# Weighted sums by token block, each product's 288 columns adjacent, in an eight-core stick-breaking attention and gated convolution kernel

## The chip, the cores and the metric

The kernel runs on the 8 cores of one Trainium2 chip. Every core computes 64 of the 512 tokens of the sequence, and no core talks to another. The time is the device time of the slowest core in microseconds (us). Engines are named as in the profile: PE is TensorE's matmuls, PEld its weight loads, DVE is VectorE, ACT ScalarE, POOL GpSimd, SP SyncE, which issues nearly all transfers.

## What is computed

The reference is a trunk of two residual layers on a sequence of 512 tokens with 2048 channels, all in float32. Layer 0 is stick-breaking attention with 16 heads of 128 channels, layer 1 a short gated convolution. Cut to what the change touches, layer 0 is:

```
xn = rmsnorm(x, g);  q, k, v, gate = split(xn @ w_in, 4)
z = q k^T * scale                      # per head, only earlier tokens are seen
log_1m = where(strict, log_sigmoid(-z), 0)
a = where(strict, exp(log_sigmoid(z) + reverse_cumsum(log_1m) - log_1m), 0)
o = a v
x = x + (o * silu(gate)) @ w_out
```

The kernel never forms v. It computes U = xn^T a (the weighted sums of the normed tokens, channels by query tokens and heads) and then o = w_v^T U per head.

## The kernel before

**Tokens.** A core owns 16 tokens of each of four blocks of 128, and in each block the two tokens ahead of them (for the convolution): `SPAN = 18` columns per block, `BLOCKS = 4`, so `Q = 72` query columns per head and `HEADS = 16`. Of the four tiles t = 0..3 of 128 key tokens, tile t is seen by the query blocks t..3, so it has `SEEN[t]` = 72, 54, 36, 18 columns per head. The weights `a_` (two halves, a rounded high part and a low rest, both fp32r) and `zm` lie tile by tile, in each tile head by head; `z_columns(t, h0, h1)` is a slice of it.

**Products.** A float32 product is made of three fp32r products (high*high, low*high, high*low; `three`), or of one fp32 product that PE issues as two passes. Splitting is done by ACT (`w_high`, `a_high`, a copy that rounds) and DVE (`w_low`, `a_low`, a subtraction).

**Weighted sums.** `weighted_x(kt)` runs for each of the 16 channel tiles kt. It issues 27 products at L1146: for t = 2, 1, 0, three kinds of product, three chunks of heads (`CHUNKS`, 6, 5 and 5 heads). Their outputs go to banks 0, 1, 2, where each head has 72 columns, of which tile t writes the last `SEEN[t]`. Tile 3, which only block 3 sees, goes with all heads to a bank of its own (`BANK_LAST`, 7) in three products of 288 columns (L1015 to L1017). Then ACT scales chunks 0 and 2 into `u` (L481), DVE chunk 1 (L723), and DVE adds bank 7 into the last 18 columns of each head (`add_last`, L731). `output_tiles(kt - 1)` (L1165, 16 heads, 32 passes) is issued behind `weighted_x(kt)`, so that the scaling of one tile lies beside the output products of the one before.

**Gates in between.** Two of four groups of gate columns are computed by `gate_half` (6 products of 512 columns, L978, into bank 6), spread between the heads of `output_tiles`; 16 halves in all, half kt + 2 in tile kt. Each half needs a weight half split by ACT (L403) and DVE (L304); the four split buffers let splitting run 4 halves ahead. When the 8 halves of a group are done, ACT applies SiLU (`gate_silu`, L487), PE transposes (`gates_transposed`, bank 7) and DVE copies (`gate_copy`). Half 8 waits for the SiLU of group 0 because it overwrites bank 6.

**Around it.** Ahead of the stage ACT and DVE make `a_` in two parts: part 0 (tiles 3, 2, 1; 1728 columns), then part 1 (tile 0; 1152 columns): `weights_exp` L463, `a_high` L469, `a_low` L709. Behind it, `y_of`, `y_high`, `y_low` multiply by the gates and split, three chunks of heads, and then the output projection of layer 0 runs (`wide`, L978, 4 groups of 8 halves of 6 products), then layer 1. Every engine executes in program order. SP issues the loads of weights in one order (`LOADS`) into 18 slots of 1 MB; a load waits until its slot's last user is done (L362).

Of the kernel before, what the change touches and what calls it, by code (L numbers as in the profile page):

```python
# [22 lines left out]
F32 = mybir.dt.float32  # L23
# [72 lines left out]
BANKS_NG = (6, 7)  # L96
BANK_U = 0
BANK_O = 3
BANK_G = 6
BANK_GT = 7  # L100
BANK_LAST = 7
BANKS_OUT0 = (0, 4, 0, 4)
# [11 lines left out]
WARM_UP = 16  # L114
GATE_TRANSPOSED = 7

# [44 lines left out]
def wait(engine, semaphore, value):  # L161

    if value > 0:
        engine.wait_ge(semaphore, value)


# [5 lines left out]
def trunk(nc, x_k, x_d, x_q, x_own, mask_in, params, w_wide, w_k, w_v, w_g, w_n, out):  # L172
    with ExitStack() as ctx:
# [93 lines left out]
        a_exp, a_hi, a_lo = sem("a_exp"), sem("a_hi"), sem("a_lo")  # L267
        u_done, u_act, u_dve, u_whole, v_done = (sem(n) for n in ("u_done", "u_act", "u_dve", "u_whole", "v_done"))
        ng_done, ng_read, ng_silu = sem("ng_done"), sem("ng_read"), sem("ng_silu")
# [53 lines left out]
        def z_columns(t, h0, h1):  # L323
            return slice(Z_AT[t] + SEEN[t] * h0, Z_AT[t] + SEEN[t] * h1)

        def part_of(part):
            return slice(*PARTS[part])

        @block.sync
        def _(sp):  # L330
# [18 lines left out]
            for n, what in enumerate(LOADS):  # L349
# [4 lines left out]
                if BEFORE[n]:  # L354
                    wait_used(LOADS[BEFORE[n][-1]])
                elif late == LATE_SLOTS + 1:
                    sp.wait_ge(o_done, len(CHUNKS))
                elif late >= 0:

                    sp.wait_ge(u_done, min(LATE_KT * (late + 1), KT))  # L360
                if n < len(LOADS) - 1:
# [32 lines left out]
        def _(act):  # L394
# [80 lines left out]

            def u_scale(kt, c):

                columns, width = columns_of(c)
                act.wait_ge(u_done, kt + 1)
                wait(act, v_done, kt - 1)  # L480
                nc.scalar.activation(u[:, kt % 2, columns], ps[:, BANK_U + c, 0:width], ACT.Copy,  # L481
                                     scale=prm[:, G_AT + kt:G_AT + kt + 1]).then_inc(u_act, 1)

# [59 lines left out]
            for kt in range(KT):  # L543

                w_high(HALVES * W_GATE + SPLITS + kt)
# [68 lines left out]
        def _(dve):  # L614
# [92 lines left out]
            def a_low(part):  # L707
                dve.wait_ge(a_hi, part + 1)
                nc.vector.tensor_tensor(a_[:, 1, part_of(part)], zm[:, part_of(part)], a_[:, 0, part_of(part)].bitcast(F32),  # L709
                                        ALU.subtract).then_inc(a_lo, 1)  # L710

# [5 lines left out]

            def u_scale(kt, c):

                columns, width = columns_of(c)  # L720
                dve.wait_ge(u_done, kt + 1)
                wait(dve, v_done, kt - 1)
                nc.vector.tensor_scalar(u[:, kt % 2, columns], ps[:, BANK_U + c, 0:width], prm[:, G_AT + kt:G_AT + kt + 1], 1.0,  # L723
                                        ALU.mult, ALU.mult).then_inc(u_dve, 1)

            def add_last(kt):

                dve.wait_ge(u_act, 2 * kt + 2)
                dve.wait_ge(u_dve, kt + 1)
                to = by_head(u[:, kt % 2, :], HEADS)[:, :, Q - SPAN:Q]  # L730
                nc.vector.scalar_tensor_tensor(to, by_head(ps[:, BANK_LAST, 0:HEADS * SPAN], HEADS), prm[:, G_AT + kt:G_AT + kt + 1], to,  # L731
                                               ALU.mult, ALU.add).then_inc(u_whole, 1)

            def gate_copy(g):
                dve.wait_ge(gate_t, g + 1)
                nc.vector.tensor_copy(gates_t[:, GROUP * g:GROUP * (g + 1), :], by_head(ps[:, BANK_GT, 0:GQ])).then_inc(gate_copied, 1)

            def y_of(c):
                dve.wait_ge(o_done, c + 1)
                dve.wait_ge(gate_copied, WIDE_GATES)  # L740
                dve.wait_ge(ng_silu, NATIVE_GATES)
                h0, h1 = CHUNKS[c]
                o = by_span(by_head(ps[:, BANK_O + c, 0:Q * (h1 - h0)], h1 - h0))
# [70 lines left out]
            for kt in range(KT):  # L814

                w_low(HALVES * W_GATE + SPLITS + kt)
                u_scale(kt, 1)
                add_last(kt)
                if kt == 8:
                    gate_copy(0)  # L820
            gate_copy(1)
            for c in range(len(CHUNKS)):
# [93 lines left out]
            for w in range(W_OUT0, W_END):  # L916
                for i in range(HALVES):
                    if w > W_OUT0 or i >= SPLITS:
                        w_low(HALVES * w + i)
# [47 lines left out]
        def _(pe):  # L967
# [123 lines left out]
            def later_sums(part):  # L1091

                pe.wait_ge(sp_lo, part + 1)
                for t in ((3, 2, 1), (0,))[part]:
                    for of, h0, h1, bank, c0 in Z_CHUNKS:
# [20 lines left out]
            def gate_half(n, m0=0, m1=3 * PART_KT):  # L1116
# [4 lines left out]
                if n == HALVES and m0 == 0:  # L1121
                    pe.wait_ge(gate_act, 1)
                wide(W_GATE + g, i, BANK_G, xqh, xql, m0, m1)

            def gates_transposed(g):
                pe.wait_ge(gate_act, g + 1)
                wait(pe, gate_copied, g)
                pe.wait_ge(u_whole, (GATE_TRANSPOSED + 2, KT)[g])
                transposes(BANK_GT, gate0, gate_t)

            def weighted_x(kt):

                wait(pe, u_act, 2 * kt)
                wait(pe, u_dve, kt)
                if kt == 0:
                    pe.wait_ge(xd_lo, TB)
                    pe.wait_ge(d_done, 2)
                    pe.wait_ge(a_lo, 1)
                for t in reversed(range(TB - 1)):
                    if kt == 0 and t == 0:  # L1140
                        pe.wait_ge(a_lo, 2)
                    xh, xl = x_tile(t, kt)
                    for product in range(3):
                        for c, (h0, h1) in enumerate(CHUNKS):
                            to = by_head(ps[:, BANK_U + c, 0:Q * (h1 - h0)], h1 - h0)[:, :, Q - SEEN[t]:Q]
                            nc.tensor.matmul(to, xl if product == 1 else xh, by_head(a_[:, int(product == 2), z_columns(t, h0, h1)], h1 - h0),  # L1146
                                             start=t == TB - 2 and product == 0, stop=t == 0 and product == 2, skip_group_check=True)

                wait(pe, u_whole, kt)
                if kt == 0:  # L1150
                    pe.wait_ge(ng_read, NATIVE_GATES)
                if kt == GATE_TRANSPOSED + 2:
                    pe.wait_ge(gate_copied, 1)
                xh, xl = x_tile(TB - 1, kt)
                last = three(ps[:, BANK_LAST, 0:HEADS * SPAN], xh, xl, *(a_[:, half, z_columns(TB - 1, 0, HEADS)] for half in range(2)), True, True)
                last.then_inc(u_done, 1)

            def output_tiles(kt):

                wait_landed(pe, ("v", kt, 0))  # L1160
                for c, (h0, h1) in enumerate(CHUNKS):
                    if c == 0:
                        pe.wait_ge(u_whole, kt + 1)
                    for h in range(h0, h1):
                        last = nc.tensor.matmul(ps[:, BANK_O + c, Q * (h - h0):Q * (h - h0 + 1)], slot(("v", kt, 0))[:, P * h:P * (h + 1)],  # L1165
                                                u[:, kt % 2, Q * h:Q * (h + 1)], start=kt == 0 and h == h0, stop=kt == KT - 1,
                                                skip_group_check=True)
                        m0, m1 = 3 * PART_KT * h // HEADS, 3 * PART_KT * (h + 1) // HEADS
                        if m1 > m0 and kt + 2 < HALVES * WIDE_GATES:
                            gate_half(kt + 2, m0, m1)  # L1170
                    if kt == KT - 1:
# [163 lines left out]
```

## Time and profile before

| | us |
|---|---|
| median of 3 runs (lowest, highest) | 645.16 (644.9, 645.36) |
| the profiled execution, its time | 645.1 |
| its span, slowest core | 643.3 |
| spans of the 8 cores | 642.1 to 643.3 |
| weighted sums and output products of attention | 228.5 to 371.5 of the span |

The time of the profiled execution is 1.8 us more than the span from its first to its last instruction. "Busy" of PE is modelled: consecutive matmuls overlap, so the distance from one start to the next, and not the duration, is what a product costs. Times inside the profile count from the start of the span.

### The profile page before, as it was taken

Reading aid. Unit: us, or ns where it says so; the run is one execution under the profiler, and the core shown is the slowest. Engines: PE = TensorE matmul, PEld = TensorE weight load, DVE = VectorE, ACT = ScalarE, POOL = GpSimd, SP = SyncE. Lnnn points to the kernel's source line nnn. Section 1 sums busy time; section 2 is a strip of 40 time slices with the busy share of each in tenths; the row PEclk is TensorE's granted clock in tenths of the full one; section 3 lists DMA queues with packets and bytes.
Section 4 is the critical chain, followed back from the end, with each engine's and each line's share of the span. In section 5 each row is a group of like instructions: output and inputs, shape, how many; then the busy total and the mean of one; then the engine's idle time right before and its main releaser. Section 6 shows DMA issues by size and latency. Waiting matters only on the chain.

```text
span 643.3 us, 10144 instructions; the slowest of 8 cores (642.1 to 643.3 us)
## 1 busy us (share of the span) xinstructions
PE 622.5 (97%) x4370; PEld 552.4 (86%) x4370; DVE 341.0 (53%) x447; ACT 295.6 (46%) x354; POOL 1.2 (0%) x9
## 2 busy tenths in 40 slices
PE   6999999999999999999999999999999999999787
PEld 5656999999999999998999965679999999999553
DVE  3788433356454252222322289973565564753997
ACT  4665325545439152222212267862534343344584
POOL 0000000000000000000000000000000000000000
PEclk8899999999999999999999999999999999999899
DMA  8999999459419833788549899999999999999990
GB/s 245 331 338 334 326 314 323 189 171 303 181 53 318 286 133 134 257 263 261 198 151 320 282 304 344 340 344 338 338 330 347 342 338 345 326 340 336 343 324 17
DMA packets 30735, 178.65 MB, mean 278 GB/s; under 512 B 3228, under 2 KB 7452, under 8 KB 10268
## 3 DMA queue, kind: packets, MB, share of 16 engines
q1 hardware_dynamic: 30320, 177.29, 82.7%
q10 hardware_dynamic: 372, 0.73, 0.5%
q8 instruction: 34, 0.56, 0.4%
q14 instruction: 9, 0.07, 0.1%
HBM read 177.48 MB, written 0.52 MB: 277 GB/s over the span
## 4 chain that ended last, share of the span: by engine, by line
PE 86%; DVE 9%; ACT 2%; DMA 1%; issue 1%; ACTq 0%; SPq 0%; DVEq 0%
PE ps L978 18%; PE ps L1189 18%; PE ps L1084 10%; PE ps L1146 9%; PE ps L1003 9%; PE ps L1065 8%; PE ps L1165 8%; DVE w_low L304 6%; PE ps L1112 2%; DMA ring<-w_wide 1%; PE ps L1100 1%; PE ps L1010 1%; PE ps L1015 0%; ACT w_high L403 0%; PE ps L1017 0%
## 5 line engine op out<-in xcount | busy, mean ns | idle before, releaser
L304 DVE TENSOR_TENSOR w_low<-ring,w_high 128x1024 fp32r<-128x1024 f32 x102 | 121.3, 1221 | 84.5 <-ACT w_high L403 84.3
L403 ACT CAST w_high<-ring 128x1024 fp32r<-128x1024 f32 x102 | 104.0, 1046 | 93.1 <-PE ps L978 50.0
L304 DVE TENSOR_TENSOR w_low<-late_ring,w_high 128x1024 fp32r<-128x1024 f32 x60 | 71.3, 1218 | 45.9 <-ACT w_high L403 45.8
L403 ACT CAST w_high<-late_ring 128x1024 fp32r<-128x1024 f32 x60 | 61.2, 1047 | 50.2 <-PE ps L1003 32.9
L1084 PE MATMUL ps<-qp,x_halves 128*128 128x288 f32 (+2 forms) x528 | 78.3, 297 | 0.0
L1165 PEld LDWEIGHTS ps<-u,ring 128*128 128x128 f32 x512 | 68.6, 191 | 3.0
L1084 PEld LDWEIGHTS ps<-qp,x_halves 128*128 128x128 f32 x528 | 69.1, 190 | 0.1
L1165 PE MATMUL ps<-u,ring 128*128 128x72 f32 x512 | 66.9, 266 | 0.0
L674 DVE SCALAR_TENSOR_TENSOR qp<-ps,prm,qp 128x360 fp32r<-128x360 f32 (+1 forms) x48 | 29.6, 618 | 63.8 <-ACT qp L430 63.7
L1146 PE MATMUL ps<-a,x_split 128*128 128x180 f32 (+5 forms) x432 | 63.3, 303 | 0.0
L1065 PE MATMUL ps<-q_scaled,ring 128*128 128x72 f32 x512 | 62.8, 271 | 0.1
L1065 PEld LDWEIGHTS ps<-q_scaled,ring 128*128 128x128 f32 x512 | 61.8, 192 | 0.4 <-issue 0.3
L1146 PEld LDWEIGHTS ps<-a,x_split 128*128 128x128 f32 x432 | 60.8, 190 | 1.3 <-ACT u L481 0.3
L430 ACT ACTIVATE qp<-ps,prm 128x360 fp32r<-128x360 f32 (+1 forms) x48 | 27.9, 582 | 72.3 <-PE ps L1065 72.3
L1189 PEld LDWEIGHTS ps<-x_gained,late_ring 128*128 128x128 f32 x512 | 59.3, 192 | 1.1
L1189 PE MATMUL ps<-x_gained,late_ring 128*128 128x72 f32 x512 | 58.8, 274 | 0.0
L1003 PE MATMUL ps<-w_high,x_split 128*128 128x512 f32 x128 | 53.2, 416 | 0.7 <-DVE w_low L304 0.7
L1003 PE MATMUL ps<-w_low,x_split 128*128 128x512 f32 x128 | 50.3, 393 | 0.0
L1189 PEld LDWEIGHTS ps<-x_gained,ring 128*128 128x128 f32 x416 | 48.4, 192 | 1.1
L1189 PE MATMUL ps<-x_gained,ring 128*128 128x72 f32 x416 | 47.9, 273 | 0.0
L978 PE MATMUL ps<-w_high,xq_high 128*72 128x512 f32 x96 | 40.9, 426 | 6.3 <-DVE w_low L304 5.2
L978 PE MATMUL ps<-w_high,xq_low 128*72 128x512 f32 x96 | 40.4, 420 | 0.0
(139 smaller groups left out, 708.8 us busy)
## 6 DMA issues: line engine op xcount, KB each, us to landing
ring<-w_wide SPq DMA_DIRECT2D x51, 1024.0 KB, 20.2
late_ring<-w_wide SPq DMA_DIRECT2D x29, 1024.0 KB, 22.6
ring<-w_k SPq DMA_DIRECT2D x16, 1024.0 KB, 14.1
ring<-w_v SPq DMA_DIRECT2D x16, 1024.0 KB, 11.1
late_ring<-w_n SPq DMA_DIRECT2D x16, 1024.0 KB, 21.7
ring<-w_n SPq DMA_DIRECT2D x13, 1024.0 KB, 20.5
ring<-w_g SPq DMA_DIRECT2D x8, 1024.0 KB, 7.8
last_a<-w_wide SPq DMA_DIRECT2D x5, 1024.0 KB, 23.8
```

Of the source, the lines that this page charges most:

```text
L304: return engine.tensor_tensor(wl[:, n % SPLITS, :], raw_part(w, i), wh[:, n % SPLITS, :].bitcast(F32), ALU.subtract)
L403: nc.scalar.copy(wh[:, n % SPLITS, :], raw_part(w, i)).then_inc(w_hi, 1)
L430: nc.scalar.activation(qp[:, kt % 2, 0, columns], ps[:, BANKS_QP[unit % 2], 0:width], ACT.Copy, scale=prm[:, G_AT + kt:G_AT + kt + 1]).the ...
L674: nc.vector.scalar_tensor_tensor(qp[:, kt % 2, 1, columns], ps[:, BANKS_QP[unit % 2], 0:width], prm[:, G_AT + kt:G_AT + kt + 1], qp[:, kt ...
L978: last = nc.tensor.matmul(ps[0:Q, bank, :], (xs_low if product == 1 else xs_high)[:, kt, :], (wl if product == 2 else wh)[:, n % SPLITS, c ...
L1003: last = nc.tensor.matmul(ps[0:2 * OWN, bank, :], xs[:, kt, :], part[:, n % SPLITS, WIDE * k:WIDE * (k + 1)], start=kt == 0 and part is wh ...
L1065: last = nc.tensor.matmul(ps[:, BANKS_QP[unit % 2], Q * (h - h0):Q * (h - h0 + 1)], slot(("k", kt, 0))[:, P * h:P * (h + 1)], q_s[:, h, :] ...
L1084: last = nc.tensor.matmul(by_head(z_bank(t, h0, h1, bank, c0), h1 - h0), x, q[:, h0:h1, Q - SEEN[t]:Q], start=kt == 0 and product == 0 and ...
L1112: last = nc.tensor.matmul(ps[:, BANKS_NG[j], Q * (i % GROUP):Q * (i % GROUP + 1)], weights[:, kt, :], xq[:, kt, :], start=kt == 0, stop=kt ...
L1146: nc.tensor.matmul(to, xl if product == 1 else xh, by_head(a_[:, int(product == 2), z_columns(t, h0, h1)], h1 - h0), start=t == TB - 2 and ...
L1165: last = nc.tensor.matmul(ps[:, BANK_O + c, Q * (h - h0):Q * (h - h0 + 1)], slot(("v", kt, 0))[:, P * h:P * (h + 1)], u[:, kt % 2, Q * h:Q ...
L1189: last = nc.tensor.matmul(ps[:, BANKS_NATIVE[stage % STAGES], Q * i:Q * (i + 1)], weights[:, kt, :], x1g[:, kt, :], start=kt == 0, stop=kt ...
```

## The change

- `a_` is written block by block: in each tile first all heads of the tile's first block, then all heads of the next, 16 * 18 = 288 adjacent columns each. `a_high` and `a_low` become one instruction per tile (three for part 0, one for part 1) that reads head by head and writes runs of 18 columns.
- `weighted_x` goes over blocks a = 3, 2, 1, 0, and for each over the tiles t = a..0 that it sees, three products each: 30 products of 288 adjacent columns into bank a. Nothing is added afterwards: `add_last` and its bank are gone.
- Each bank is scaled by one instruction of 288 columns that writes runs of 18 columns of `u`: blocks 3 and 1 on ACT, 2 and 0 on DVE, each when its own bank is done (`u_done` now counts blocks). PE's wait for the scaled banks of the tile before is now one per block.
- The outputs of the heads move from banks 3, 4, 5 to 4, 5, 7, and the transposed gates from bank 7 to bank 6. Group 0 is transposed after output tile 6, which now carries no gate half; the later halves move back by one tile (half kt + 1 in tile kt), so half 15 lies in tile 14. Half 8 waits for the copy of the transposed gates.
- One split fewer is made ahead in the stage: half 3 of the output projection is now split behind `y_high` (ACT) and `y_low` (DVE).
- Layer 1 is untouched.

```
+TILES_OF = ((3, 2, 1), (0,))
+BANKS_U = (0, 1, 2, 3)
+BANKS_O = (4, 5, 7)
+GATE_TRANSPOSED = 6
+BLOCK_OF = ((3, 1), (2, 0))
...
-                nc.scalar.copy(a_[:, 0, part_of(part)], zm[:, part_of(part)]).then_inc(a_hi, 1)
+                for t in TILES_OF[part]:
+                    nc.scalar.copy(weights_by_block(t, 0), weights_by_head(t)).then_inc(a_hi, 1)
...
+                for t in TILES_OF[part]:
+                    dve.wait_ge(a_hi, TB - t)
+                    nc.vector.tensor_tensor(weights_by_block(t, 1), weights_by_head(t), weights_by_block(t, 0).bitcast(F32),
+                                            ALU.subtract).then_inc(a_lo, 1)
...
+        def weights_by_block(t, half):
+            return a_[:, half, z_columns(t, 0, HEADS)].rearrange("p (a h n) -> p h a n", h=HEADS, a=BLOCKS - t)
+        def weights_of_block(t, half, a):
+            first = Z_AT[t] + HEADS * SPAN * (a - t)
+            return a_[:, half, first:first + HEADS * SPAN]
+        def u_block(kt, a):
+            return by_head(u[:, kt % 2, :], HEADS)[:, :, SPAN * a:SPAN * (a + 1)]
+        def wait_block(engine, kt, a):
+            engine.wait_ge(u_done, BLOCKS * kt + BLOCKS - a)
...
+def gate_behind(kt):
+    return kt + 2 if kt < GATE_TRANSPOSED else kt + 1 if kt > GATE_TRANSPOSED else None
+def split_in(kt):
+    return SPLITS + kt if kt < GATE_TRANSPOSED + 2 else SPLITS + kt - 1 if kt > GATE_TRANSPOSED + 2 else None
...
             def weighted_x(kt):
-                wait(pe, u_act, 2 * kt)
-                wait(pe, u_dve, kt)
-                for t in reversed(range(TB - 1)):
-                    for product in range(3):
-                        for c, (h0, h1) in enumerate(CHUNKS):
-                            nc.tensor.matmul(to, xl if product == 1 else xh, by_head(a_[:, int(product == 2), z_columns(t, h0, h1)], h1 - h0),
-                wait(pe, u_whole, kt)
+                for a in reversed(range(BLOCKS)):
+                    on_dve = a in BLOCK_OF[1]
+                    if kt > 0:
+                        pe.wait_ge(u_dve if on_dve else u_act, 2 * (kt - 1) + BLOCK_OF[on_dve].index(a) + 1)
+                    for t in reversed(range(a + 1)):
+                        if kt == 0 and a == BLOCKS - 1:
+                            pe.wait_ge(a_lo, TB - t)
+                        xh, xl = x_tile(t, kt)
+                        for product in range(3):
+                            last = nc.tensor.matmul(ps[:, BANKS_U[a], 0:HEADS * SPAN], xl if product == 1 else xh,
+                                                    weights_of_block(t, int(product == 2), a),
+                                                    start=t == a and product == 0, stop=t == 0 and product == 2)
+                    last.then_inc(u_done, 1)
...
 -                w_high(HALVES * W_GATE + SPLITS + kt)
-                u_scale(kt, 0)
-                u_scale(kt, 2)
-                if kt == 7:
+                if split_in(kt) is not None:
+                    w_high(HALVES * W_GATE + split_in(kt))
+                for a in BLOCK_OF[0]:
+                    u_scale(kt, a)
+                if kt == GATE_TRANSPOSED + 1:
                     gate_silu(0)
...
-                    if w > W_OUT0 or i >= SPLITS:
+                    if w > W_OUT0 or i >= SPLITS - 1:
                         w_high(HALVES * w + i)
```

## Rows read from the trace of the kernel before

**Rows 1.** The profile page, its head and part 1.
```profile
span 643.3 us, 10144 instructions; the slowest of 8 cores (642.1 to 643.3 us)
...
PE 622.5 (97%) x4370; PEld 552.4 (86%) x4370; DVE 341.0 (53%) x447; ACT 295.6 (46%) x354; POOL 1.2 (0%) x9
```

**Rows 2.** Busy time by stretch: PE, PEld, DVE, ACT, POOL, granted clock, DMA share, GB/s.
```profile
228.50:372.00 143.50, 142.39 (x1094) 137.49 (x1093) 41.57 (x57) 37.48 (x55) 0.00 (x0) 1.00 0.68 223
...
360.00:372.00 12.00, 12.00 (x101) 11.80 (x100) 4.58 (x9) 3.26 (x6) 0.00 (x0) 1.00 0.77 246
...
372.00:420.00 48.00, 47.68 (x217) 29.77 (x216) 42.81 (x46) 38.25 (x46) 0.00 (x0) 1.00 0.99 333
...
540.00:580.00 40.00, 40.00 (x293) 37.21 (x293) 22.47 (x34) 16.14 (x19) 0.00 (x0) 1.00 1.00 333
```

**Rows 3.** Timeline of PE at two passes of weighted_x, kt = 7 and kt = 15.
```profile
287.51 3.95 PE L1146 MATMUL ps<-a,x_split 128*128 128x216 f32 x27
...
291.30 0.29 PE L1015 MATMUL ps<-a,x_split 128*128 128x288 f32 x1
...
291.70 0.78 PE L1165 MATMUL ps<-u,ring 128*128 128x72 f32 x6
...
360.04 1.14 PE L1146 MATMUL ps<-a,x_split 128*128 128x216 f32 x9
...
361.01 0.47 PE L1146 MATMUL ps<-a,x_split 128*128 128x324 f32 x2
...
362.25 0.52 PE L1146 MATMUL ps<-a,x_split 128*128 128x432 f32 x2
...
363.83 0.29 PE L1015 MATMUL ps<-a,x_split 128*128 128x288 f32 x1
...
364.22 2.01 PE L1165 MATMUL ps<-u,ring 128*128 128x72 f32 x17
```

**Rows 4.** Timeline around the SiLU of gate group 0, kt = 7.
```profile
291.90 0.62 ACT L481 ACTIVATE u<-ps,prm 128x432 f32<-128x432 f32 x1 [3.14 <-PE ps L1017]
...
292.86 0.68 ACT L487 ACTIVATE gate<-ps,small 72x512 f32<-72x512 f32 x1
...
293.59 0.45 PE L978 MATMUL ps<-w_high,xq_high 128*72 128x512 f32 x1 [1.11 <-ACT gate L487]
...
293.88 0.78 PE L1165 MATMUL ps<-u,ring 128*128 128x72 f32 x6
...
294.47 0.43 PE L978 MATMUL ps<-w_high,xq_low 128*72 128x512 f32 x1
...
297.44 0.43 PE L978 MATMUL ps<-w_low,xq_high 128*72 128x512 f32 x1
...
297.96 1.05 ACT L403 CAST w_high<-ring 128x1024 fp32r<-128x1024 f32 x1 [4.42 <-PE ps L978]
```

**Rows 5.** Timeline from the end of the stage, transposes of group 1 to the output projection.
```profile
367.64 0.38 PEld L1010 LDWEIGHTS ps<-ident,gate 72*128 72x128 f32 x4
367.75 0.42 PE L1010 MATMUL ps<-ident,gate 72*128 72x72 f32 x4
...
371.54 0.43 PE L978 MATMUL ps<-w_high,y_high 128*72 128x512 f32 x1
...
373.98 3.07 ACT L403 CAST w_high<-late_ring 128x1024 fp32r<-128x1024 f32 x3
...
375.06 4.63 DVE L304 TENSOR_TENSOR w_low<-late_ring,w_high 128x1024 fp32r<-128x1024 f32 x4 [0.42 <-ACT w_high L403]
```

**Rows 6.** The chain that ended last, 351 to 392: start, us, what.
```profile
351.34 3.78 PE ps L1146 x27
...
360.20 3.79 PE ps L1146 x27
...
364.38 3.52 PE ps L1165 x32
...
371.74 16.69 PE ps L978 x72
```

**Rows 7.** Timeline of ACT, DVE and PE ahead of the first pass.
```profile
224.28 1.63 ACT L469 CAST a<-z_masked 128x1728 fp32r<-128x1728 f32 x1
225.82 1.16 ACT L463 ACTIVATE z_masked<-z_masked 128x1152 f32<-128x1152 f32 x1
...
227.07 1.16 ACT L469 CAST a<-z_masked 128x1152 fp32r<-128x1152 f32 x1
...
228.26 1.36 DVE L709 TENSOR_TENSOR a<-z_masked,a 128x1152 fp32r<-128x1152 f32 x1 [0.35 <-ACT a L469]
...
228.74 3.95 PE L1146 MATMUL ps<-a,x_split 128*128 128x216 f32 x27
```

**Rows 8.** Groups of instructions, shapes apart, 228 to 372.
```profile
L1146 PE MATMUL ps<-a,x_split 128*128 128x180 f32 x96 | 16.6, 266 | 0.0
...
L1017 PE MATMUL ps<-a,x_split 128*128 128x288 f32 x16 | 4.7, 295 | 0.0
...
L723 DVE TENSOR_SCALAR u<-ps,prm 128x360 f32<-128x360 f32 x16 | 9.5, 593 | 28.6 <-PE ps L1017 28.6
...
L304 DVE TENSOR_TENSOR w_low<-ring,w_high 128x1024 fp32r<-128x1024 f32 x12 | 14.7, 1226 | 41.5 <-ACT w_high L403 41.5
...
L731 DVE SCALAR_TENSOR_TENSOR u<-ps,prm,u 128x288 f32<-128x288 f32 x16 | 8.3, 518 | 8.2 <-ACT u L481 8.2
...
L481 ACT ACTIVATE u<-ps,prm 128x432 f32<-128x432 f32 x16 | 9.9, 621 | 48.7 <-PE ps L1017 48.7
```

**Rows 9.** Waits of ACT, first 60 us, then the whole line L362.
```profile
ACT w_high L403 <- DMA ring<-w_wide: 8.2, 8, 2.9
...
  ACT w_high L403: 8.2, 8
```

More of the change, by code:

```diff
@@ L267, in trunk @@
         a_exp, a_hi, a_lo = sem("a_exp"), sem("a_hi"), sem("a_lo")
[L268 removed]
+        u_done, u_act, u_dve, v_done = (sem(n) for n in ("u_done", "u_act", "u_dve", "v_done"))
         ng_done, ng_read, ng_silu = sem("ng_done"), sem("ng_read"), sem("ng_silu")
@@ L358, in _ @@
                 elif late >= 0:
-                    sp.wait_ge(u_done, min(LATE_KT * (late + 1), KT))
+                    sp.wait_ge(u_done, BLOCKS * min(LATE_KT * (late + 1), KT))
                 if n < len(LOADS) - 1:
@@ L474, in native_silu, with u_scale @@
                 nc.scalar.activation(gates_t[:, heads, :], gates_t[:, heads, :], ACT.Silu).then_inc(ng_silu, 1)
-            def u_scale(kt, c):
-                columns, width = columns_of(c)
-                act.wait_ge(u_done, kt + 1)
+            def u_scale(kt, a):
+                wait_block(act, kt, a)
                 wait(act, v_done, kt - 1)
-                nc.scalar.activation(u[:, kt % 2, columns], ps[:, BANK_U + c, 0:width], ACT.Copy,
-                                     scale=prm[:, G_AT + kt:G_AT + kt + 1]).then_inc(u_act, 1)
+                nc.scalar.activation(u_block(kt, a), u_bank(a), ACT.Copy, scale=prm[:, G_AT + kt:G_AT + kt + 1]).then_inc(u_act, 1)
             def gate_silu(g):
@@ L814, in _ @@
             for kt in range(KT):
[L816 to L819, printed above, removed]
+                if kt == GATE_TRANSPOSED + 2:
                     gate_copy(0)
+                if split_in(kt) is not None:
+                    w_low(HALVES * W_GATE + split_in(kt))
+                for a in BLOCK_OF[1]:
+                    u_scale(kt, a)
             gate_copy(1)
@@ L1093, in later_sums @@
                 pe.wait_ge(sp_lo, part + 1)
-                for t in ((3, 2, 1), (0,))[part]:
+                for t in TILES_OF[part]:
                     for of, h0, h1, bank, c0 in Z_CHUNKS:
@@ L1127, in gates_transposed @@
                 wait(pe, gate_copied, g)
-                pe.wait_ge(u_whole, (GATE_TRANSPOSED + 2, KT)[g])
-                transposes(BANK_GT, gate0, gate_t)
+                transposes(BANK_G, gate0, gate_t)
             def weighted_x(kt):
-                wait(pe, u_act, 2 * kt)
-                wait(pe, u_dve, kt)
                 if kt == 0:
@@ L1162, in output_tiles @@
                     if c == 0:
-                        pe.wait_ge(u_whole, kt + 1)
+                        pe.wait_ge(u_act, 2 * kt + 2)
+                        pe.wait_ge(u_dve, 2 * kt + 2)
+                    if kt == 0 and c == len(CHUNKS) - 1:
+                        pe.wait_ge(ng_read, NATIVE_GATES)
                     for h in range(h0, h1):
-                        last = nc.tensor.matmul(ps[:, BANK_O + c, Q * (h - h0):Q * (h - h0 + 1)], slot(("v", kt, 0))[:, P * h:P * (h + 1)],
+                        last = nc.tensor.matmul(ps[:, BANKS_O[c], Q * (h - h0):Q * (h - h0 + 1)], slot(("v", kt, 0))[:, P * h:P * (h + 1)],
                                                 u[:, kt % 2, Q * h:Q * (h + 1)], start=kt == 0 and h == h0, stop=kt == KT - 1,
@@ L1168, in output_tiles @@
                         m0, m1 = 3 * PART_KT * h // HEADS, 3 * PART_KT * (h + 1) // HEADS
-                        if m1 > m0 and kt + 2 < HALVES * WIDE_GATES:
-                            gate_half(kt + 2, m0, m1)
+                        n = gate_behind(kt)
+                        if m1 > m0 and n is not None and n < HALVES * WIDE_GATES:
+                            gate_half(n, m0, m1)
                     if kt == KT - 1:
```

47 lines of the change are left out of this document (11 added, 36 removed).

## The prediction

> **What bounds the kernel now.** I read the page first: PE is busy 97% of the span and its weight loads 86%, DVE 53%, ACT 46% [rows 1]. Busy time of PE says little by itself, so next the busy time by stretch: in the attention stage (228.5 to 372) PE is busy 142.4 of 143.5 us at a granted clock of 1.00 (the 2.4 GHz level), DVE and ACT together 79, and the transfers take 0.68 of the queues' time [rows 2]. The stage is PE's, and a nanosecond taken from a product there is a nanosecond of the span, unless something later waits for another thing. Two stretches warn: from 372 on the transfers are at 0.99 to 1.00, and in 372 to 420 DVE is busy 42.8 of 48 us [rows 2].
>
> Then the timeline of one pass of weighted_x, for the distance between starts [rows 3]. In the pass kt = 15 the nine products of tile 2 start at 360.04, those of tile 1 at 361.01, of tile 0 at 362.25, the three of tile 3 at 363.83, and the next work at 364.22: 0.97, 1.24, 1.58 and 0.39 us for 1728, 2592, 3456 and 864 columns. Per column that is 0.56, 0.48, 0.46 and 0.45 ns. The pass kt = 7 takes 4.19 us, kt = 15 4.18 us.
>
> The reader is to see that tile 2 is the dear one. Its products have 216 and 180 columns. At 0.455 ns per column a 180-column product would take 0.082 us, but a pass of an output product, which has 72 columns and also a load of 128 x 128 weights, takes 3.52 / 32 = 0.110 us [rows 6]. So a product with fresh weights doesn't come faster than about 0.11, however few its columns are, and 0.97 - 1728 * 0.455 ns = 0.18 us of the pass is this floor. Tile 1 loses 1.24 - 1.18 = 0.06, tile 0 nothing.
>
> **The products.** After the change a pass has 10 pairs of block and tile, 3 products each: 30 products, as before, and 8640 columns, as before. What changes is the even size, 288, over the floor. The form exists already: L1015 to L1017 are three products of 288 adjacent columns, stationary tile and bank of the same kind. They take 0.39 in one pass and 0.40 in the other [rows 3], so 0.132 each, 3.95 us for 30, against 4.185: 0.235 us per pass, and **3.8 us** in 16. Bounds: at 0.130, 0.285 per pass or 4.6; at 0.135, 0.135 per pass or 2.1.
>
> The Trainium skill (PSUM — Partial Sum Buffer, Specifications) says that any non-contiguous access pattern in PSUM slows matmuls significantly; by that the outputs of tiles 1 and 2, which write 54 or 36 of each head's 72 columns, would be the dear ones, and the new ones all cheap. The trace agrees only in sign: tile 1, strided, has 0.48 ns per column against 0.46 of the adjacent tile 0, 0.05 us in a pass, which the sum above already has.
>
> **The first gate's wait goes.** In tile 6 half 8 waits for the SiLU of group 0: the six passes of output product start at 291.70, the gate product at 293.59, where the same six take 293.88 to 294.47, 0.59 [rows 3, 4]. The wait is worth 1.89 - 0.59 = 1.30 us. After the change tile 6 carries no gate half. Its 32 passes take 3.5 us [rows 6], in which the two scalings (288 columns each, under the 0.62 of 432) and the SiLU (0.68) end, and the transposes need not wait. Half 8 waits for the copy, which stands first in DVE's work of tile 8; behind it wait that tile's scalings, and PE needs them only a tile later. Between the transposes and half 8 lies a whole pass of weighted_x, 4 us. The transfer of x_own that ACT issues behind the SiLU stays in the same tile. So **-1.3**; should this cover be short, at most these 1.3 stay.
>
> **A new wait at the end of the stage.** Half 15 now lies in tile 14, its last product is the last instruction there, and the transposes of group 1 stand right behind it with nothing between. The row to read is the last gate product of a tile: it starts at 297.44, lasts 0.43, and ACT's split that waits for it starts at 297.96, so 0.52 after its start [rows 4]. Then the SiLU 0.68, and 0.05 to PE (292.86 + 0.68 to 293.59): the weight load of the transposes comes 1.25 after the start of that product, their matmul 0.11 later (367.64 to 367.75) [rows 5]. Without the wait it would come some 0.3 after. **+1.05**, bounds 0.9 and 1.3. Before, this SiLU lay beside tile 14's passes. The copy and y_of stand behind the transposes with one tile of output products between, as now.
>
> **One split less ahead.** Half 3 of the output projection is now split behind y_high and y_low. These end as before relative to PE; the split that now starts at 373.98 (half 4) will be half 3's, and its low part starts at 375.06 [rows 5]. One low part lasts 1.23 [rows 8] and four in a row 4.63, so 1.13 more for each further one: the first is ready near 376.3. PE starts the projection at 371.54 and takes 16.69 / 12 = 1.39 us per half [rows 5, 6], so it wants half 3 at 375.7: it stands **0.6 us** (bounds 0.2, if DVE's first one comes sooner, and 0.9). Half 4 follows 1.14 later against 1.39 of PE, so DVE regains ground and the wait doesn't repeat. DVE's 42.8 of 48 us [rows 2] says that it just has the room.
>
> **The weights' splitting.** ACT's first cast of 1728 columns becomes three. The next instruction started 1.54 after it though it lasts 1.63 [rows 7]; two more instructions cost about 0.1 each, 0.2. Then exp, the cast of tile 0 and its low part follow in series, and the low part ends at 229.62 + 0.2 = 229.82 where it ended at 228.26 + 1.36. Before, tile 0 was needed after 18 products. Now block 3's last three products need it after nine: 228.74 + 9 * 0.132 = 229.93, and the weight load is issued a little sooner. **+0.1**, bounds 0 and 0.5. DVE's parts for tiles 3 and 2 start under ACT's. That tile 3's and 2's low parts are all that is wanted first gains nothing, because PE still has gate half 0 ahead of this pass.
>
> **At nothing.** The scaling: four instructions of 288 columns per pass, under the 0.59 to 0.62 of 360 and 432 columns, and DVE's `add_last` (0.52) goes [rows 8]. Each bank is read while PE has blocks or 3.5 to 5 us of output products ahead; without this cover each would cost 0.5 per pass, 8 us. The waits of PE, one per block, are on work done a tile ago. The writes in runs of 18: `add_last` already writes 288 columns so in 0.518, no slower than a 360-column neighbour in 0.593 [rows 8]. SP's loads wait on the same points of PE's work, which come earlier by what PE gained. From 360 to 372 the queues are at 0.77, so they wait for PE there and the saturated stretch behind starts earlier as well [rows 2].
>
> **Sum.** -3.8 - 1.3 + 1.05 + 0.6 + 0.1 = -3.35. The profiled execution took 645.1, practically the median of the runs shown (645.16), so **641.8 us**. With all bounds at their good end -4.6 - 1.3 + 0.9 + 0.2 = -4.8, or 640.4; at their bad end -2.1 - 1.3 + 1.3 + 0.9 + 0.5 = -0.7, or 644.5.
>
> **Rivals.**
>
> *The transfers set the end.* They are at 0.99 to 1.00 from 372 [rows 2]; if the last weights come no sooner, PE waits for them and the time is 645.1 - 0 to 1. For it speaks the saturation, against it that all waits of the splitting for a landing (8 of them, 8.2 us) are in the first 60 us [rows 9], none in the late stages, and the 0.77 before. Chance 0.12.
>
> *Adjacent products run at the clock.* 288 columns at 2.4 GHz are 0.120 us, 3.6 per pass, a gain of 9.4, with the rest 636.2. Against it stand the 0.132 of L1015 to L1017, adjacent already. The Trainium skill (TensorE: Matmul & The Clock Gate, Back-to-back issue gap) gives N / 2.4 + 2.5 ns for isolated products, 122.5 ns here, an estimate of 637.5 by that page; the rows don't agree, with 132. Chance 0.04.
>
> *Writes in runs of 18 are slow on ACT (slower than before).* No row shows ACT writing so. The place is the chain ahead of the first pass: ACT's 1.63 and 1.16 and DVE's 1.36 [rows 7], 4.15 us, on which PE would wait. The gain of 3.3 is used up, and 1.3 lost, from 4.6 us more, so from a rate 2.1 times slower; at three times it is +8.3, 650 us. In the passes it would stay hidden: per 8.9 us of a tile ACT has 1.05 + 2 * 0.5. Against it stands DVE's L731. Chance 0.06.
>
> *Forecast*, 0.78: of it 0.04 within 0.2%.
>
> Differences under 0.2% (1.3 us) can't be told from no change here. Faster takes the forecast's 0.74 and the second rival's 0.04: 0.78. Same takes 0.04 and 0.11 of the transfers: 0.15. Slower takes the writes' 0.06 and 0.01: 0.07. The range goes from 640.2 to 644.6, which holds the forecast's bounds and, at the top, part of the transfers' case.
>
> **What would show it.** In a pass of weighted_x, 30 starts 0.131 to 0.133 apart, 3.95 us in all; from one pass to the next 8.6 where it was 360.20 - 351.34 = 8.86 [rows 6]. No wait for L487 at kt = 7, one of about 1.05 at the transposes behind tile 14. A wait of PE for w_low, 0.6, in the fourth half of the projection. Wrong would be: starts 0.14 apart (then 288 adjacent columns over changing banks aren't L1015's form), waits for landings after 372, or a wait for `a_low` or a scaling that repeats in every pass.

## The result and the profile after

The changed kernel takes 642.07 us (median of 6 runs, 641.63 to 643.84) where the kernel before took 645.12 beside it: ratio 0.9956, 95% interval 0.9946 to 0.9967, so 2.8 us faster (the two medians lie 3.05 apart, the stages below 2.88). Slow runs, as one of the kernel before with 684.92, are left out of every ratio. The forecast was 641.8 in a range of 640.2 to 644.6.

All of it lies in two places. The table gives, from the starts of PE's products, the median over the eight cores of each kernel: attention from the first product of weighted_x to the first of the output projection, then the first four halves of that projection (to the start of the fifth), and the rest up to the end.

| us | before | after | difference |
|---|---|---|---|
| up to the first weighted sum | 227.7 | 227.6 | -0.1 |
| attention | 142.80 | 139.20 | -3.60 |
| first four halves of the projection | 5.59 | 6.31 | +0.72 |
| the other 28 halves | 40.19 | 40.20 | 0.0 |
| layer 1 up to its projection | 177.28 | 177.28 | 0.0 |
| layer 1's projection to the end | 49.26 | 49.22 | 0.0 |

The page of the changed kernel, its head, part 1 and the two groups of the weighted sums in part 5, looks nearly as before [rows 1]; PE is 4 us less busy in a span 2.8 us shorter:

```profile
span 640.5 us, 10130 instructions; the slowest of 8 cores (639.2 to 640.5 us)
...
PE 618.6 (97%) x4370; PEld 548.4 (86%) x4370; DVE 339.7 (53%) x449; ACT 293.8 (46%) x356; POOL 1.2 (0%) x9
...
L1170 PE MATMUL ps<-a,x_split 128*128 128x288 f32 x480 | 66.4, 295 | 0.0
L1170 PEld LDWEIGHTS ps<-a,x_split 128*128 128x128 f32 x480 | 65.5, 188 | 0.8
```

One pass, kt = 15, in the timeline of PE, which answers to [rows 3]:

```profile
353.95 4.14 PE L1170 MATMUL ps<-a,x_split 128*128 128x288 f32 x30
357.93 0.45 PE L1185 MATMUL ps<-u,ring 128*128 128x72 f32 x3
```

Thirty products in 3.98 us, 0.1327 each, where the old pass took 4.18. The chain that ended last shows the passes and what follows them, as in [rows 6]:

```profile
336.80 3.98 PE ps L1170 x30
345.46 3.98 PE ps L1170 x30
354.12 3.98 PE ps L1170 x30
...
362.81 0.69 ACT gate L518
363.55 0.47 PE ps L1034 x4
...
365.39 0.56 DVE y_raw L769
...
366.10 0.56 ACT y_high L523
...
369.83 1.05 ACT w_high L435
370.91 1.24 DVE w_low L314
```

From pass to pass it is 8.66 (345.46 - 336.80) where it was 8.86. The chain leaves PE twice, where the old chain stayed on PE: for ACT's SiLU ahead of the transposes, and from 365.39 to 372.14, where y_of, y_high and y_low of the three chunks and then the split of the projection's fourth half follow each other on DVE and ACT. The waits of PE from 225 to 380 name the same two and no third; the wait for L487 in tile 6 [rows 4] is gone:

```profile
PE ps L1034 <- ACT gate L518: 0.8, 1, 0.8
PE ps L1002 <- DVE w_low L314: 0.5, 1, 0.5
```

The timeline around tile 6 (nothing between its 32 passes, the transposes right behind) and around both waits, against [rows 4, 5]:

```profile
289.52 3.69 PE L1185 MATMUL ps<-u,ring 128*128 128x72 f32 x32
293.04 0.42 PE L1034 MATMUL ps<-ident,gate 72*128 72x72 f32 x4
...
362.34 0.43 PE L1002 MATMUL ps<-w_low,xq_high 128*72 128x512 f32 x1
...
362.81 0.68 ACT L518 ACTIVATE gate<-ps,small 72x512 f32<-72x512 f32 x1 [4.58 <-PE ps L1002]
...
363.55 0.47 PE L1034 MATMUL ps<-ident,gate 72*128 72x72 f32 x4 [0.77 <-ACT gate L518]
...
371.37 0.40 PE L1002 MATMUL ps<-w_low,y_high 128*72 128x512 f32 x1
372.28 0.42 PE L1002 MATMUL ps<-w_high,y_high 128*72 128x512 f32 x1 [0.51 <-DVE w_low L314]
```

A wait in such a row is the time in which PE is idle by its modelled ends; what it costs is the distance of the starts. 362.34 to 363.55 is 1.21, where 0.3 would do. 371.37 to 372.28 is 0.91, where 0.23 would do (367.66 to 367.89 in the same projection).

### The profile page after: what moved, and what is told of

The parts are those of the page before. It is cut to its first block, busy times and chain, and to the rows that moved or that the text cites. A ratio compares the mean times of both kernels' runs of the same rounds, so it can differ in the third digit from the quotient of the medians.

```text
span 640.5 us, 10130 instructions; the slowest of 8 cores (639.2 to 640.5 us)
## 1 busy us (share of the span) xinstructions
PE 618.6 (97%) x4370; PEld 548.4 (86%) x4370; DVE 339.7 (53%) x449; ACT 293.8 (46%) x356; POOL 1.2 (0%) x9
## 4 chain that ended last, share of the span: by engine, by line
PE 83%; DVE 9%; DMA 4%; ACT 3%; issue 1%; SPq 1%; DVEq 0%; ACTq 0%
PE ps L1210 18%; PE ps L1002 15%; PE ps L1170 10%; PE ps L1108 10%; PE ps L1027 10%; PE ps L1089 9%; PE ps L1185 8%; DVE w_low L314 6%; DMA ring<-w_wide 4%; PE ps L1136 2%; PE ps L1124 1%; ACT w_high L435 1%; PE ps L1034 1%; ACT softplus_sb L482 0%; DVE z_masked L717 0%
## 5 line engine op out<-in xcount | busy, mean ns | idle before, releaser
L1170 PE MATMUL ps<-a,x_split 128*128 128x288 f32 x480 | 66.4, 295 | 0.0
L1170 PEld LDWEIGHTS ps<-a,x_split 128*128 128x128 f32 x480 | 65.5, 188 | 0.8
L1002 PE MATMUL ps<-w_low,xq_high 128*72 128x512 f32 x96 | 39.4, 411 | 0.0
```

The source lines that it names most:

```text
L1002: last = nc.tensor.matmul(ps[0:Q, bank, :], (xs_low if product == 1 else xs_high)[:, kt, :], (wl if product == 2 else wh)[:, n % SPLITS, c ...
L1170: last = nc.tensor.matmul(ps[:, BANKS_U[a], 0:HEADS * SPAN], xl if product == 1 else xh, weights_of_block(t, int(product == 2), a), start= ...
```

## Experiments

Each was timed beside the kernel before on its own chip. In the texts of what was expected, times are such of a chip on which before takes 645.1; the chips that these runs got gave 645.7 to 646.2 for it, so the ratio is what counts.

**The new order of the gates alone.** The kernel before, with the gates and splits ordered as in the changed one (`GATE_TRANSPOSED = 6`, `gate_behind`, `split_in`, `SPLITS - 1`, the copy first in tile 8), everything of the products as before:

```
-                        if m1 > m0 and kt + 2 < HALVES * WIDE_GATES:
-                            gate_half(kt + 2, m0, m1)
+                        n = gate_behind(kt)
+                        if m1 > m0 and n is not None and n < HALVES * WIDE_GATES:
+                            gate_half(n, m0, m1)
```

> The kernel before with the new order of the gates alone (tile 6 without a gate half, half 15 in tile 14, one split less ahead), products, banks and scaling as before. By the theory of steps as read from the traces of before and after: -1.3 for the wait in tile 6, +0.8 for the wait at the transposes, +0.75 for the fourth half of the projection, so +0.25 us, 645.4 where before is 645.1. By the rival, that the new order is itself the gain (its wait of 1.3 goes, the new ones are covered), -1.3, 643.8. By the other rival, that the new order costs as much as it looks and the products bring more than the passes show, +1 or more, 646.

Measured 646.1 beside 645.68, ratio 1.0005 (0.9995 to 1.0014). Attention is 142.43 us (median of the cores), 0.37 less than before, the first four halves are 6.31, 0.72 more: together +0.35, where the step theory said +0.25. The interval leaves out the -1.3 of the rival (ratio 0.998). The order of the gates is no gain; it is what this edit pays for its fourth bank. The changed kernel's attention is 3.23 us shorter than this one's, and its projection the same: that is what the products bring, 16 * 0.20.

**The split put back ahead.**

```
                 if kt == KT - 1:
                     gate_silu(1)
+                    w_high(HALVES * W_OUT0 + SPLITS - 1)
...
                 y_of(c)
                 y_low(c)
+                if c == 0:
+                    w_low(HALVES * W_OUT0 + SPLITS - 1)
```

> The changed kernel with the split of the projection's half 3 put back ahead: on ACT behind the SiLU of group 1, on DVE behind the first y_low. By the theory of steps the wait of PE at the fourth half goes, -0.75 us against the changed kernel, 641.3, ratio to before 0.9944. By the rival, that the later weight transfers set the end of the kernel, nothing: 642.1, ratio 0.9955, and the wait turns up at a later half instead.

Measured 642.94 beside 645.68, ratio 0.9953 (0.994 to 0.9967). The expected 0.75 did not come: by the ratio nothing can be told from the changed kernel (0.9956), and the first four halves take 6.03 instead of 6.31, not 5.59. The timeline shows why. The low part stands ahead of the second y_of on DVE, all that follows on y comes later, and with it ACT's next split (371.96), whose low part the fifth half awaits; that one's start is now late:

```profile
368.20 1.22 DVE L314 TENSOR_TENSOR w_low<-late_ring,w_high 128x1024 fp32r<-128x1024 f32 x1
369.33 0.48 DVE L770 TENSOR_TENSOR y_raw<-ps,gates_t 128x320 f32<-128x320 f32 x1
...
371.96 3.89 ACT L435 CAST w_high<-late_ring 128x1024 fp32r<-128x1024 f32 x4
...
374.41 0.43 PE L1005 MATMUL ps<-w_high,y_high 128*72 128x512 f32 x1 [0.26 <-DVE w_low L314]
```

The wait moved by one half and fell from 0.72 to 0.44. It did not move to the transfers, which was the rival.

**The transposes inside tile 15.** Behind its first six heads, so that the SiLU lies beside them:

```
                     if kt == KT - 1:
                         last.then_inc(o_done, 1)
+                        if c == 0:
+                            gates_transposed(1)
...
-            gates_transposed(1)
             output_tiles(KT - 1)
```

> The changed kernel with the transposes of gate group 1 put into tile 15, behind its first six heads, so that the SiLU lies beside those. PE's 0.8 us wait at the transposes goes, but the first y_of needs the copied gates and comes only some 0.4 sooner, and half 0 of the projection waits for it. Theory of steps: -0.4 us against the changed kernel, 641.7, ratio 0.9948, with a wait of PE of about 0.4 for y_low at the projection's start. Rival (everything of the 0.8 comes back): 641.3. Rival (transfers set the end): 642.1.

Measured 642.48 beside 645.68, ratio 0.9954 (0.994 to 0.9968). By the ratio nothing can be told from the changed kernel (0.9956); by stage, attention is 138.66, 0.54 less (0.4 was expected), and the first four halves are 6.35. PE no longer waits for the SiLU, and waits 0.3 for `y_low` instead:

```profile
PE ps L1002 <- DVE w_low L314: 0.6, 1, 0.6
PE ps L1002 <- DVE y_low L775: 0.3, 1, 0.3
```

**Halves 8 and 9 both in tile 7.** Half 15 is in tile 13 again, and the fourth split is made in the stage:

```
-    return kt + 2 if kt < GATE_TRANSPOSED else kt + 1 if kt > GATE_TRANSPOSED else None
+    return () if kt == GATE_TRANSPOSED else (kt + 1, kt + 2) if kt == GATE_TRANSPOSED + 1 else (kt + 2,)
...
-    return SPLITS + kt if kt < GATE_TRANSPOSED + 2 else SPLITS + kt - 1 if kt > GATE_TRANSPOSED + 2 else None
+    return SPLITS + kt
```

(In tile 8 the scaling goes ahead of the split, on ACT and DVE.)

> The changed kernel with gate halves 8 and 9 both in tile 7 and half k + 2 in tile k behind it, so that half 15 lies in tile 13 again and the fourth split is made in the stage as before. Both new waits should go: -0.8 - 0.75 = -1.55 us against the changed kernel, 640.5, ratio 0.993. If scaling of tile 8 comes late behind the longer tile 7, a wait below 0.5 us once. Rival (transfers set the end, or DVE in the output projection): 641.5 to 642.1.

Measured 641.42 beside 645.68, ratio 0.9939 (0.9926 to 0.9951). PE waits for nothing from 225 to 385. Attention is 138.46, the first four halves 5.59: 0.74 + 0.72 = 1.46 less than the changed kernel (1.55 was expected). Both new waits were the order's, and neither is needed.

**Halves spread.** As the last, but tile 7's twelve gate products one by one:

```
-                        for n in gate_behind(kt):
-                            if m1 > m0 and n < HALVES * WIDE_GATES:
-                                gate_half(n, m0, m1)
+                        behind = gate_behind(kt)
+                        products = 3 * PART_KT * len(behind)
+                        for m in range(products * h // HEADS, products * (h + 1) // HEADS):
+                            n, m0 = behind[m // (3 * PART_KT)], m % (3 * PART_KT)
+                            if n < HALVES * WIDE_GATES:
+                                gate_half(n, m0, m0 + 1)
```

> As the kernel with halves 8 and 9 in tile 7, but the twelve gate products of that tile go one by one between its 16 heads instead of two at a time behind the same head. In the traces the second half of that tile costs 1.4 us as a pair, and a half that is spread 1.15 (tile with it 8.66, tile 6 without it 7.72 less 0.23 for the transposes). Theory that a gate product hides part of the weight load of the head behind it: tile 7 takes 0.25 less, attention 138.2 where it was 138.46, ratio near 0.9935. Rival, that the 1.4 is the half itself: no difference. It would be the fastest version either way.

Measured 641.64 beside 646.22, ratio 0.9931 (0.9917 to 0.9944), the fastest of all versions. Attention is 138.16, 0.30 less than with the pairs (0.25 was expected), so the second half's price was not the half's own. First two rows of the kernel with the pairs, then three of this one, core 4 of each:

```profile
299.58 0.66 PE L1006 MATMUL ps<-w_high,xq_high 128*72 128x512 f32 x2
300.08 0.78 PE L1189 MATMUL ps<-u,ring 128*128 128x72 f32 x6
```

```profile
297.02 0.43 PE L1006 MATMUL ps<-w_high,xq_high 128*72 128x512 f32 x1
297.30 0.34 PE L1189 MATMUL ps<-u,ring 128*128 128x72 f32 x2
297.43 0.43 PE L1006 MATMUL ps<-w_high,xq_low 128*72 128x512 f32 x1
```

A pair of gate products takes 0.50 us, 0.27 and 0.23. Set apart, the second costs 0.27 too, but the passes of heads beside it take less: two between gate products 0.13 (297.30 to 297.43), where two among others take 0.22. The 0.04 lost and the 0.09 gained leave 0.05, and six times that is the 0.30. That a weight load is what is hidden there stays argued.

**The changed kernel again**, as its companion on the same chip:

> The changed kernel once more, beside the version with the halves spread and on its chip, for the size of what is left on the table. Theory: 0.9955 of before, attention 139.2, first four halves of the projection 6.31; the version beside it 1.7 us faster.

Measured 643.52 beside 646.22, ratio 0.9963 (0.9946 to 0.998); attention 139.19, first four halves 6.32. So the version with the halves spread is 1.9 us faster by the medians and 1.76 by these two stages (1.7 was expected). On this chip the granted clock fell to 0.81 in the projection in both kernels, behind the two stages, which stood at 1.00: with the halves spread for some 15 us on four cores and some 7 on the other four, here for some 15 on four and some 5 on two. The other 28 halves take 41.38 and 41.27 us (median of the cores), where they take 40.2 on the other chips.

**Weights read head by head.** The changed kernel with the storage of before (ACT's and DVE's writes of `a_` are contiguous again; cut to the products):

```
-                            last = nc.tensor.matmul(ps[:, BANKS_U[a], 0:HEADS * SPAN], xl if product == 1 else xh,
-                                                    weights_of_block(t, int(product == 2), a),
+                            last = nc.tensor.matmul(u_bank(a), xl if product == 1 else xh,
+                                                    by_head(a_[:, int(product == 2), z_columns(t, 0, HEADS)], HEADS)[:, :, SPAN * (a - t):SPAN * (a - t + 1)],
```

> The changed kernel with the weights left head by head, as before, so that a block's product reads 16 runs of 18 columns (tile 3's are still adjacent) and writes 288 adjacent ones; ACT and DVE write the weights contiguously. Before, the scores' products that read 16 runs of 18 started 0.146 apart where adjacent ones of 288 took 0.131. Theory that runs read cost about 1 ns each: 27 of a pass's 30 products take 0.014 more, 0.37 per pass, +5.9 us, 648 where before is 645, slower than before by 3. Rival that only the even size over the weight-load floor counts: as the changed kernel, 642.1.

Measured 649.91 beside 646.05, ratio 1.0058 (1.0043 to 1.0073): slower than before. A pass takes 4.39 in the chain, 0.41 more than with adjacent reads, and the 27 products that read runs carry it, 0.015 each:

```profile
334.41 4.40 PE ps L1170 x30
343.50 4.39 PE ps L1170 x30
```

Attention is 145.76, 6.56 over the changed kernel (5.9 was expected). So blocks of 288 without the storage by block are a loss; this half of the edit decides its sign.

**Outputs written in runs.** Reads adjacent, 18 of 24 columns written per head; the scaling reads the bank in the same runs:

```
-            return by_head(ps[:, BANKS_U[a], 0:HEADS * SPAN], HEADS)
+            return by_head(ps[:, BANKS_U[a], 0:HEADS * U_STEP], HEADS)[:, :, 0:SPAN]
```

> The changed kernel with each block's bank laid out with 24 columns per head, of which a product writes 18: reads adjacent, writes in 16 runs. By the rows of before (tile 1, 54 of 72 columns, 0.003 us more than adjacent for 5 runs) 16 runs cost up to 0.010 per product: +4.8 us at most, 647, and if only reads matter, nothing, 642.1. By the Trainium skill's rule on non-contiguous access in PSUM (PSUM page, Specifications) the products would be clearly slower; what that is in time the rule does not put in a number, so it is borne out by anything above the 4.8.

Measured 643.15 beside 646.05, ratio 0.996 (0.9948 to 0.9972), attention 139.19 against 139.20. Sixteen runs of 18 columns in PSUM cost nothing that can be seen:

```profile
L1171 PE MATMUL ps<-a,x_split 128*128 128x288 f32 x480 | 66.4, 295 | 0.0
...
346.65 3.98 PE ps L1171 x30
355.30 3.98 PE ps L1171 x30
```

**Tile 2 with fewer columns.** The kernel before, 108 columns in each of tile 2's products; the sums of tile 2 for the other heads are left out:

```
                         for c, (h0, h1) in enumerate(CHUNKS):
+                            h1 = h0 + 3 if t == 2 else h1
```

> The kernel before, with the products of tile 2 cut to three heads of each chunk, 108 columns instead of 216 or 180 (the sums of tile 2 for the other heads are left out). Floor theory (a product with a load of 128 columns of weights doesn't come faster than 0.11): the nine products of a pass take 1.0 where they took 0.97, and the time stays within 0.5 us of before. Rival, that a product costs by its columns alone: 756 columns less per pass, 0.34 us, -5.5 us, 639.6.

Measured 645.87 beside 646.05, ratio 1.0002 (0.9992 to 1.0012), attention 142.80, to a hundredth that of before. The 27 products start over the same 3.79 us as with 756 columns more:

```profile
334.04 3.79 PE ps L1147 x27
...
L1147 PE MATMUL ps<-a,x_split 128*128 128x108 f32 x144 | 17.8, 269 | 0.0
```

The floor is shown directly. By the starts (mean of all passes and cores) the nine products of tile 2 take 0.95 with 108 columns and 0.98 with 180 and 216, and the nine of tile 1 behind them take the 0.03 back. That the weights' load sets the floor is suggested by products of 72 columns in the kernel before: with 128 x 128 weights they start 0.11 apart (output passes), with 72 x 128 weights 0.06 (the four transposes, 367.75 to 368.00); a transpose is another kind of product, so this alone doesn't show it.

**Two products of three.** The changed kernel; x's high part times the weights' low part is left out:

```
-                        for product in range(3):
+                        for product in range(2):
```

> The changed kernel with two of the three products in the weighted sums (high with the low part of the weights is left out): 10 products less per pass. PE theory: -1.33 us per pass, -21.2 us, 621 where the changed kernel is 642. Rival, that the transfers set the end when PE comes sooner: the projection and layer 1 grow and less than 18 of the 21 us arrive; the point at which it turns is then between.

Measured 622.62 beside 646.05, ratio 0.9635 (0.9619 to 0.9651). A pass takes 2.65 (20 * 0.1325), attention 118.36, 20.84 less than in the changed kernel, and everything behind it is as long as there to 0.05 us, but for layer 1's projection, 0.4 shorter. (This last stretch takes 48.7 to 49.3 in the other runs, so the 0.4 says nothing.) The transfers followed: their share in the stage rose and reached 1.00 only behind it (columns as in [rows 2]), and from 70 us on no split waited for a landing.

```profile
228.00:347.00 119.00, 118.05 (x932) 112.99 (x930) 35.69 (x54) 36.20 (x54) 0.00 (x0) 1.00 0.82 264
347.00:395.00 48.00, 47.16 (x216) 29.16 (x216) 43.10 (x49) 37.29 (x44) 0.00 (x0) 1.00 1.00 337
```

## Why the prediction was right, and where it was off

| step | predicted | measured | from |
|---|---|---|---|
| products | -3.8 | -3.2 | pass to pass 8.86 to 8.66; changed kernel against the order alone, 3.23 |
| wait in tile 6 | -1.3 | -1.3 | gone; see below |
| wait at the transposes | +1.05 | +0.95 | 0.93 by the starts, 0.99 by the order alone; see below |
| fourth half of the projection | +0.6 | +0.72 | stage 5.59 to 6.31 |
| the weights' splitting | +0.1 | under 0.1 | the first pass takes 4.04 instead of 3.98 |
| sum | -3.35 | -2.8 | -3.60 + 0.72 by stage |

**What bounds the kernel** was read rightly: what PE saved or lost in this stage came out at the end, -20.7 (ratio 0.9635 less 0.9956) as well as +6.6 (1.0058 less 0.9956).

**The products** were mis-sized by a sixth, within the bounds given (2.1 to 4.6; 16 times 0.135 is 2.16). The mechanism holds: the cut to 108 columns left the time alone, so tile 2's products stood at a floor that does not depend on their columns, which the prediction ascribes to the weight loads. The term was 30 times 0.132 = 3.95; it is 3.98, and the base, 4.185 per pass, was good. Three products in a row, read from rows with two decimals, gave 0.39 and 0.40; over all 16 passes and 8 cores of the kernel before they take 0.3966. So ten times three are 3.966, and half of the 0.03 is the reading of two decimals. A thousandth of a microsecond per product is 0.5 us of the kernel here; the three should have been taken over all passes. Why thirty take 3.98 and not 3.966 isn't shown.

**The first gate's wait** went entirely. The order alone shows its size, in the distances from the start of one pass of weighted_x to the next (medians of the cores). Tile 6 lies in one of 10.19 us before and in one of 7.93 there, which has no gate half but the transposes (0.22). As other distances are 8.86, a half costs 1.15. The three distances from tile 6 on add up to 28.22 before and to 25.73 in the order alone; of the 2.49 the half is 1.15 and the wait 1.34.

**The new wait at the transposes** was the right step, some 0.1 too large. The last gate product and the transposes start 1.20 apart, where 0.27 would do: 0.93. In the order alone the last distance, from pass 15 to the projection, grows from 11.50 to 13.64, by the half's 1.15 and by 0.99. The prediction's 1.36 for this distance counts 0.11 from the weight load to its matmul on top of 0.05 from the SiLU to PE, but the row at 293.59 [rows 4] is a matmul already: the SiLU ends at 363.49 and the transposes' matmul starts at 363.55. With half 15 back in tile 13 the last distance is 11.30 where it is 13.44 in the changed kernel, 2.14 less, and tile 7 takes 1.40 more with its second half in pairs, 1.11 more with it spread: 0.74 and 1.03 in all.

**One split less ahead** was the right place, its price 0.12 short. DVE's low part started 3.52 after the projection's first product (367.39), as in [rows 5] (371.54 to 375.06), and ended at 372.14; PE's product came 0.14 behind it, and this hand-over was not in the sum. Nor did the prediction see that the wait is one of a chain, which begins where PE ends the first heads' outputs: moving only the split moves the wait to the fifth half.

**The sum** promised 0.55 too much: 0.6 by the products and 0.12 by the fourth half, less the 0.1 and 0.05 of the two terms that were priced too high. The bad end of the range, 644.5, kept the whole -1.3 of tile 6, though the text let the cover fail; it held.

**At nothing.** The scaling and PE's waits per block cost nothing in any pass. DVE takes 0.517 for its 288 columns in runs, ACT 0.504, against 0.518 before for `add_last` on DVE:

```profile
L755 DVE TENSOR_SCALAR u<-ps,prm 128x288 f32<-128x288 f32 x32 | 16.5, 517 | 18.9 <-PE ps L1170 18.9
...
L513 ACT ACTIVATE u<-ps,prm 128x288 f32<-128x288 f32 x32 | 16.1, 504 | 34.8 <-PE ps L1170 34.8
```

**The rivals.** The transfers do not set the end, even 20.8 us further. Adjacent products don't run at the clock's 0.120, they start 0.1327 apart. (The 637.5 set beside that rival adds up to 637.4 from the prediction's own terms.) The writes in runs of 18 on ACT, the slower case, are at full pace: from the first cast of the weights to the exp behind it are 1.75 us where it was 1.54 [rows 7], the 0.2 of two more instructions, and tile 0's cast and low part take 1.17 and 1.36 where they took 1.16 and 1.36:

```profile
223.72 1.84 ACT L502 CAST a<-z_masked 128x288 fp32r<-128x288 f32 x3
...
225.47 1.16 ACT L495 ACTIVATE z_masked<-z_masked 128x1152 f32<-128x1152 f32 x1
226.71 1.17 ACT L502 CAST a<-z_masked 128x1152 fp32r<-128x1152 f32 x1
...
227.91 1.36 DVE L742 TENSOR_TENSOR a<-z_masked,a 128x1152 fp32r<-128x1152 f32 x1 [1.26 <-ACT a L502]
```

The Trainium skill's rule of non-contiguous access in PSUM (PSUM — Partial Sum Buffer, Specifications), which the prediction set beside tile 1's 0.48 ns per column, is not borne out by these runs, and the measurement stands: writes in 16 runs per product left attention at 139.19 where it was 139.20. So tile 1's small loss was hardly its strided output. Part of it is the first product behind tile 2's, which with 324 columns is followed 0.18 later, where the next of this size is followed after 0.15. Timeline of PE of the kernel before, kt = 15:

```profile
361.19 0.42 PE L1146 MATMUL ps<-a,x_split 128*128 128x270 f32 x2
...
361.44 0.44 PE L1146 MATMUL ps<-a,x_split 128*128 128x324 f32 x2
...
361.59 0.42 PE L1146 MATMUL ps<-a,x_split 128*128 128x270 f32 x2
```

(Its start at 361.01 is in [rows 3].) What costs is runs on the read side, 0.015 for sixteen. The prediction had not priced that, though the storage by block is half of the change and the scores' products, read in the same way, were in the trace.

## What to carry to other kernels

A product that needs fresh weights of 128 x 128 costs 0.11 us here with 72 columns as with 108, 180 or 216, and up to some 240 by estimate (0.11 over 0.00046 per column), so split work so that each product has more than that; and keep what it reads adjacent, since 16 runs of 18 columns cost 0.015, while the output may be strided. When an edit needs one more PSUM bank, the order that makes room for it can take back a good part of the gain: look at the last instruction ahead of each dependent step, and try moving one piece of filler work before accepting a wait. By stage the changed kernel is 2.9 us faster than before; the version with its halves spread, which differs from it in the order of gates and splits alone, is 4.6 (142.80 to 138.16).

## What was not expected of the hardware

- A matmul's writes to PSUM in 16 runs of 18 columns cost nothing (attention 139.19 against 139.20), its reads of the moving operand in 16 runs of 18 cost 0.015 us each (6.56 us over 432 products).
- A gate product of 512 columns costs less between two heads than behind another gate product: tile 7 with twelve of them took 0.30 us less when they were spread one by one. The passes of heads beside a gate product start closer together (0.06 and 0.08 apart instead of 0.11). A weight load seems to lie beside the long product; that cause is only argued.
- On one chip the granted clock fell to 0.81 in the projection while PE was fully busy (4.00 of 4 us in the slice), in both kernels that ran there; on the other chips it stood at 1.00 in the same stretch. The 28 halves behind the first four took 1.1 to 1.2 us more (median of the cores). One slice of the kernel with the halves spread:

```profile
378.00:382.00 4.00, 4.00 (x17) 2.48 (x16) 3.12 (x4) 3.14 (x5) 0.00 (x0) 0.81 1.02 334
```
